# A decoder layer on eight cores: the channel mixer's normed rows turned by transposing DMAs instead of TensorE

**Trace summary.** One profiled execution on the slowest core, in us unless ns is written; L12 is line 12 of the kernel. 1 busy time (PEld: TensorE's weight loads), 2 busy tenths in 40 slices (PEclk: granted clock), 3 DMA queues, 4 the chain that ended last, 5 costly groups with the idle time before them and its releaser, 6 DMA issues.

```text
span 1705.3 us, 33759 instructions; the slowest of 8 cores (1679.1 to 1705.3 us)
## 1 busy us (share of the span) xinstructions
PE 1565.4 (92%) x11056; PEld 766.2 (45%) x11056; DVE 1101.9 (65%) x1665; ACT 790.9 (46%) x1063; POOL 665.4 (39%) x988
## 2 busy tenths in 40 slices
PE   4999998878787768979999999999999999999997
PEld 2454544545455443434444444444444444444443
DVE  1444446667677785845884884784794794794774
ACT  1455556656567565332451551542541542542550
POOL 0000000000003233556485485485475575565534
PEclk9999999999898789989999999999999999999999
DMA  9668857878867117742431441541531541531421
GB/s 160 136 131 167 147 148 175 178 177 178 198 172 234 63 60 219 193 124 96 171 130 66 182 149 40 208 149 38 210 127 58 187 149 51 198 117 57 149 75 50
DMA packets 78234, 235.07 MB, mean 138 GB/s; under 512 B 22512, under 2 KB 47216, under 8 KB 59760
## 3 DMA queue, kind: packets, MB, share of 16 engines
q1 hardware_dynamic: 71296, 195.17, 33.6%
q0 software_dynamic: 6768, 37.75, 14.2%
HBM read 228.70 MB, written 49.28 MB: 163 GB/s over the span
## 4 chain that ended last, share of the span: by engine, by line
PE 72%; issue 8%; DVE 8%; DMA 7%; ACT 3%; POOL 3%; DVEq 0%; SPq 0%; ACTq 0%; POOLq 0%
PE pall L663 28%; PE pall L684 17%; PE pall L556 5%; PE pall L524 5%; PE pall L571 5%; PE pall L631 5%; PE pall L551 3%; DVE sb_pt L896 2%; DMA sb_tabA<-etab 2%; PE pall L592 2%; DMA sb_at<-accT_d 1%; POOL sb_xr L997 1%; DMA sb_xb<-x_d 1%; DMA sb_vB<-v_d 1%; ACT sb_pt L741 1%
## 5 line engine op out<-in xcount | busy, mean ns | idle before, releaser
L663 PE MATMUL pall<-sb_hT,sb_wu 128*128 128x512 bf16 x2816 | 623.7, 380 | 10.3 <-DVE sb_ys L955 7.8
L663 PEld LDWEIGHTS pall<-sb_hT,sb_wu 128*128 128x128 bf16 x2816 | 274.7, 98 | 339.2 <-issue 13.4
L801 ACT ACTIVATE sb_ys<-pall,sb_cst 128x512 f32<-128x512 f32 x352 | 254.4, 774 | 299.6 <-PE pall L663 285.9
L741 ACT ACTIVATE sb_pt<-pall 128x1024 bf16<-128x1024 f32 (+1 forms) x236 | 237.1, 1015 | 179.7 <-PE pall L592 178.9
L684 PE MATMUL pall<-sb_wd,sb_gT 128*128 128x512 bf16 x1408 | 310.3, 381 | 10.6 <-DMA sb_wd<-w_down 10.6
L1080 POOL TENSOR_TENSOR sb_gT<-sb_ys 128x512 bf16<-128x512 f32 x176 | 191.8, 1090 | 128.4 <-ACT sb_ys L781 128.2
L684 PEld LDWEIGHTS pall<-sb_wd,sb_gT 128*128 128x128 bf16 x1408 | 137.4, 98 | 176.4 <-issue 16.8
L946 DVE SCALAR_TENSOR_TENSOR sb_ys<-pall,sb_cst,sb_ys 128x512 f32<-128x512 f32 x176 | 131.3, 746 | 83.7 <-ACT sb_ys L801 82.6
L781 ACT ACTIVATE sb_ys<-sb_ys 128x512 f32<-128x512 f32 x176 | 110.8, 630 | 131.1 <-POOL sb_ys L1092 129.3
L997 POOL TENSOR_TENSOR sb_xr<-sb_xr,sb_gb 128x1024 f32<-128x1024 f32 x64 | 151.1, 2361 | 43.3 <-DVE sb_xr L841 42.7
L999 POOL TENSOR_TENSOR sb_xr<-sb_xr,sb_gb 128x1024 f32<-128x1024 f32 x64 | 150.6, 2354 | 9.2
(11 more groups left out here) (80 smaller groups left out, 1548.6 us busy)
## 6 DMA issues: line engine op xcount, KB each, us to landing
sb_wu<-wup_d SPq DMA_DIRECT2D x88, 1024.0 KB, 5.4
sb_xb<-x_d SPq DMA_DIRECT2D x24, 1024.0 KB, 7.5
sb_xr<-x SPq DMA_DIRECT2D x32, 512.0 KB, 6.6
y<-sb_xr SPq DMA_DIRECT2D x31, 512.0 KB, 3.0
wup_d<-w_up POOLq DMA_DIRECT2D x11, 1024.0 KB, 13.8
sb_xb<-xT POOLq DMA_DIRECT2D x8, 1024.0 KB, 10.8
x_d<-sb_xb SPq DMA_DIRECT2D x8, 1024.0 KB, 4.5
accT_d<-sb_oT SPq DMA_DIRECT2D x64, 128.0 KB, 4.0
```

The source lines that it names most:

```text
L663: mm = pe.matmul(pall[:, pair_banks(u)[half], :], lhsT=wu[k % NWU][:, kc, off + half * 128:off + half * 128 + 128], rhs=hT[t % 2][:, kc, : ...
L741: act.activation(out=pt[i % NPT][:, :, lo:512], in_=pall[:, SLOT_BANK[("S", i)]:SLOT_BANK[("S", i)] + 2, lo:512], func=AF.Exp, scale=0.125 ...
L801: act.activation(out=ys[n % NY][:, half, 0:TT], in_=pall[:, pair_banks(PAIRS_T * t + i)[half], :], func=AF.Identity, scale=col(C_CW + cc * ...
```

**Starting point.**

| | before |
|---|---|
| median of 3 runs | 1703.78 us |
| lowest | 1701.24 us |
| profiled execution, its own time | 1706.9 us |
| its span, slowest core (all cores) | 1705.3 us (1679.1 to 1705.3) |
| TensorE busy | 1565.4 us (92%) |
| VectorE, ScalarE, GpSimd busy | 1101.9, 790.9, 665.4 us |
| mean of one ScalarE copy to `hT` (32 of them) | 1.01 us |
| share of DMA engine time, SyncE's and ScalarE's queue | 33.6% |
| chain that ended last | TensorE 72%, VectorE 8%, issue 8%, DMA 7% |

**Computes.**

```python
D_MODEL, BATCH, SEQ, D_FF, CONV_WIDTH = 1024, 8, 4096, 2816, 3
for _ in range(DEPTH):                                   # DEPTH = 1
    proj = h @ w_in
    oa = rms_norm(mixer_a(qa, ka, va, sinks_a), norm_a_g)   # sliding window, 128 keys
    ob = rms_norm(mixer_b(qb, kb, vb), norm_b_g)            # three dilated patterns
    mix = jnp.concatenate([oa, ob], axis=-1) @ w_o
    h = layer_norm(ALPHA * h + mix, ln1_g, ln1_b)
    u = causal_dwconv(h @ w_up, conv_w, conv_b)
    gate, val = u[..., :D_FF], u[..., D_FF:]
    ff = (jax.nn.gelu(gate) * val) @ w_down
    h = layer_norm(ALPHA * h + ff, ln2_g, ln2_b)
```

**Patch.** From the second tile on, the turn of the normed rows is one transposing DMA for each subtile, 128 x 1024 bf16, from `hb` to `hT`, both in SBUF, issued by SyncE at the place of `tr` in the common order. TensorE and ScalarE leave these units out; the first tile's rows are still turned by TensorE. The first up unit of a tile waits for the four DMAs. The next squares, which overwrite `hb`, wait for the DMAs instead of the matmuls.

```diff
-SIDE = [u for u in ORDER if u[0] in ("rms", "wo", "tr")]
+SIDE = [u for u in ORDER if u[0] in ("rms", "wo")]
...
+        hT_in = sem("hT_in")
...
-                    pe.wait_ge(hT_done, 4 * t + i + 1)
+                    pe.wait_ge(hT_done, i + 1)
...
             for kind, t, i in ORDER:
-                if kind in ("rms", "wo", "tr"):
+                if kind in ("rms", "wo"):
...
-                    if i == 0:
-                        pe.wait_ge(hT_done, 4 * t + 4)
+                    if i == 0 and t == 0:
+                        pe.wait_ge(hT_done, 4)
+                    elif i == 0:
+                        pe.wait_ge(hT_in, 64 * t)
...
             def square(t, i):
                 act.wait_ge(at_in, 16 * (t + 1))
-                if t > 0:
-                    act.wait_ge(tr_mm, 4 * t)
+                if t > 1:
+                    act.wait_ge(hT_in, 64 * (t - 1))
+                elif t > 0:
+                    act.wait_ge(tr_mm, 4)
...
             def keep_turned(t, i):
                 act.wait_ge(tr_mm, 4 * t + i + 1)
-                if t >= 2:
-                    act.wait_ge(up_mm, 2 * NJ * (t - 1))
...
-                elif kind == "tr":
-                    if (t, i) == (1, 0):
-                        attention_over(act)
-                    keep_turned(t, i)
...
+                elif kind == "tr":
+                    sp.wait_ge(hb_done, 4 * t + i + 1)
+                    if t >= 2 and i == 0:
+                        sp.wait_ge(up_mm, 2 * NJ * (t - 1))
+                    sp.dma_start(out=hT[t % 2][:, :, i * 128:(i + 1) * 128], in_=hb[:, i, :], transpose=True).then_inc(hT_in, 16)
                 elif kind == "ln2b":
                     sp.wait_ge(zb_done[1], 4 * t + i + 1)
                     sp.dma_start(out=y_v[:, NSUB * t + i, :], in_=xr[t % 2][:, i, :]).then_inc(y_out[i], 16)
```

**Estimate beforehand.** The prediction took TensorE to bound the channel mixer. From 1704 us it subtracted 20 us given back, added 79 us of gaps at seven tile borders and 20 us of slower matmuls: 1783 us, range 1742 to 1848 us.

**Outcome.** The kernel now needs 4.1% more time.

The changed kernel takes 1774.03 us (median of 4 runs, 1767.06 to 1776.19). Its ratio to the kernel before is 1.0413, 95% interval 1.0361 to 1.0465: slower by 4.1%, about 70 us. In some executions of any of these kernels the cores of one die show a lower granted clock and take some per cent longer; the ratios leave these out, the medians do not.

What follows compares the result with a forecast made beforehand.

Steps and rivals of the forecast that it cites:

- TensorE bounds this stage: In the channel mixer, TensorE bounds the kernel: up, down and output projections follow each other without a gap.
- The fourth transpose is issued 4.3 us too late: At tile borders, SyncE issues it behind the third normed output subtile's store, 4.3 us after TensorE wants its result.
- the other three have slack: The first three transposes of each tile only matter if each takes over 10 us.
- 7 us for the transpose itself: Behind a 512 KB store landing in 3.0 us, 3 to 5 us more for 256 KB turned; gap about 11 us.
- Slow matmuls after a gap: After each tile-border gap, matmuls run slower, costing some 2.8 us more each, 20 us in seven tiles.
- 20 us given back by the work taken off TensorE: Channel mixer: transposing matmuls of 28 row units removed, 17.1 us busy and 3.3 us idle, all on the path; at most 20 us.

**Why the prediction was right.**

The prediction was slower, 1783 us (1742 to 1848 us); 1774 us was measured. **The main cause is the place of each tile's fourth transpose in SyncE's queue.** It stands behind a wait for GpSimd's work on the third output subtile, which ends 3.9 us after TensorE is done with the tile, and its own 3.9 us follow. With the last two transposes of each tile moved ahead of the stores and all else equal, the kernel took 1703.7 us, ratio 0.9996: all of the loss is gone.

- **TensorE bounds this stage: right.** The gaps at the seven borders, 58.1 us in all, went into the time in full (sum below).
- **The fourth transpose is issued 4.3 us too late, since it waits for an output subtile, and the other three have slack: right.** In the changed kernel GpSimd ended 3.9 us after TensorE was ready, and SyncE issued the transpose 4.4 us after it. With TensorE still turning the rows and only that wait given to it as well, the kernel took 1742.6 us, ratio 1.024, with 25.0 us of waits. The third transpose of the tile traced was issued 9.6 us before TensorE was ready.
- **7 us for the transpose itself: mis-sized.** It was 3.9 us, so the gap was 8.3 us and not 11, and the seven cost 58 us and not 79. The prediction added the store's 3.0 us to 3 to 5 us guessed for the turning. A plain copy of the same bytes at the same place took 3.7 us from issue to the next matmul, behind the same store, so turning adds only about 0.2 us. How much of the 3.9 us the store just ahead of it adds was not tried.
- **Slow matmuls after a gap: right in kind, 2.8 us each was too much.** The granted clock is 0.60 in the first 4 us after the gap, a mixture of its two levels, 1.2 and 2.4 GHz. The up stretch of 128 matmuls that takes 27.79 us at full clock took 29.3 to 30.5 us at the six borders where the trace shows it by itself, 2.0 us more on average, about 14 us in seven and not 20. With TensorE kept busy through the gap by 36 matmuls of no use, the clock stayed full and the time was 1761.0 us, 13 us less.
- **20 us given back by the work taken off TensorE: mis-sized.** With nothing turned from the second tile on the kernel took 1698.6 us, ratio 0.997 (0.995 to 0.999), and a tile 130.1 instead of 131.07 us: about 1 us a tile, 7 us in all by the trace, 5 us by the ratio. The prediction took the busy time of the transposing matmuls (17.1 us) and their waits (3.3 us) for time on the path. The busy time of matmuls overlaps: one subtile's eight transposing matmuls are shown with 0.61 us but hold the next matmul back by only 0.45 us. And half of them stood where VectorE was a step behind, so that TensorE, coming sooner, waited for it 1.4 to 1.7 us instead.

The terms as measured, by tile: 8.3 us of gap and 2.0 us of slow matmuls, less 0.9 us saved, is 9.4 us; the traces show (1646.25 - 802.09) / 6 = 140.69 us a tile in the changed kernel against 131.07 us, 9.6 us more. Seven of them are 67 us of the 69.4 us between the two profiled spans. Every core shows the same: from the first down unit of the first tile to the end it takes 1019.0 to 1021.8 us in the changed kernel and 953.7 to 955.3 us in the kernel before. In the prediction's sum the gaps were 21 us and the slow matmuls 6 us too high, and the saving, which is subtracted, was some 13 us too high as well; part of the closeness of 1783 to 1774 us is luck, as these errors offset each other.

The Trainium skill, "DMA: Bandwidth & Descriptors", section "Latency and other measured facts", gives a transposing DMA 261 GB/s on one kernel, with a middle dimension that is not contiguous; by that figure 256 KB would move in an estimated 1.0 us. No run here shows that rate by itself. The time that counts here, from issue to TensorE's next matmul, was 3.9 us, and 3.7 us for a plain copy of the same bytes. The Trainium skill, on the same page, section "Rules for kernel authors", says to issue a DMA early and wait on its semaphore late; the run with the transposes moved ahead, ratio 0.9996 against 1.0413, agrees with it, within one queue.

The Trainium skill, "TensorE: Matmul & The Clock Gate", section "HAM oscillation — how this bites in real kernels", tells that a wait for DMA between stretches of matmuls can put the engine back to 1.2 GHz each time. The trace agrees: 12 matmuls in the first 4 us after a gap of 8.3 us and 20 in the next 4 us.

**What to carry to other kernels.**

Work that is moved to a queue of DMAs inherits every wait that stands ahead of it in that queue: write down when the last of those waits ends and compare it with the time at which the result is wanted, before asking how fast the transfer is. A DMA whose source is ready early belongs ahead of stores that wait for a late result. When work is taken off the bounding engine, price it by how far it holds the next instruction back and look which engine is a step behind there; here 20 us of busy time and waits were worth 5 to 7 us.

**What was not expected of the hardware.**

In the first tile, while GpSimd loads the down weights, a transposing DMA was very slow on some cores. On the changed kernel's slowest core one of them held SyncE's queue for 13.71 us where 1.2 to 1.7 us is usual, and TensorE then waited 22.9 us for the down weights. Timeline and waits of that core:

```profile
724.16 13.71 SPq L1233 DMA_TRANSPOSE sb_hT<-sb_sqhb  x1
737.97 0.53 SPq L1155 DMA_DIRECT2D sb_wu<-wup_d  x1
...
PE pall L687 <- DMA sb_wd<-w_down: 22.9, 1, 22.9
```

In the profiles of the three kernels with transposing DMAs, one profile of each (the changed one, with the transposes moved ahead, with the gap kept busy), that wait was above 13.1 us on 3 of 8 cores, up to 22.9, 21.4 and 20.0 us, and on the cores with these longest waits one transposing DMA held SyncE for 13.7, 10.1 and 10.4 us. Without them it was at most 11.7 us (before), 11.7 us (the late wait alone), 13.1 us (nothing turned) and 12.6 us (plain copies). So it goes with turning and not with the bytes. This may be why the kernel with the early transposes is not as fast as the one that turns nothing (0.9996 against 0.997; the two intervals overlap). From the first down unit to the end the two take the same (947.8 to 949.2 and 947.6 to 949.0 us on the cores), so the difference lies ahead of that unit, which starts at 751.9 us on the slowest core of the one and at 743.2 us on that of the other. But the start of that unit differs between the cores of every profile, that of the kernel before too, by 18 to 27 us, so the late weights are not shown to be the cause; nor was it tried why the transfers slow each other.

A transposing DMA also takes more of the issuing queue: in the changed kernel a median of 1.4 to 1.5 us of SyncE on every core, against 0.60 us for a plain copy of the same bytes.

With TensorE still turning and only the wait for GpSimd added, the gaps were 3.4 to 3.8 us long. Behind six of the seven TensorE's granted clock was lower (0.56 over 3.6 us in one of them); behind the other, 3.44 us long, it stayed full (1.00 over 3.6 us) and the 128 matmuls took 27.79 us. The length of the gap alone doesn't tell them apart, as gaps of 3.42 and 3.43 us were among the six.
